# All query tiles choose their keys in sixteen rounds, and the first sparse pairs wait for fewer rotations

**Profiler page.** The page is one execution under the profiler, slowest core; times in us unless marked ns, Lnnn a source line. Parts: engine busy times, 40 slices in busy tenths (PEclk is TensorE's granted clock), DMA queues, the critical chain, the costliest instruction groups (busy, mean ns, idle before and its releaser), DMA issues.

```text
span 1664.3 us, 24669 instructions
## 1 busy us (share of the span) xinstructions
PE 1617.1 (97%) x10008; PEld 1288.3 (77%) x10008; DVE 998.7 (60%) x1501; ACT 713.9 (43%) x1112; POOL 473.9 (28%) x169
## 2 busy tenths in 40 slices
PE   9999999999999998999999999998999999999998
PEld 7778688887777786778888886775678888888887
DVE  4356635786999999984563656977865212222123
ACT  4482433334555467565433333336763322222122
POOL 2221124342000000000344332234773344344332
PEclk9999999999999999999999999999999999999999
DMA  5232012335654554546744342322003333322322
GB/s 177 77 101 76 27 52 80 98 102 144 148 150 122 146 148 114 120 108 212 238 130 139 96 105 58 103 63 85 1 1 101 93 85 102 101 80 81 98 87 85
DMA packets 271382, 172.01 MB, mean 103 GB/s; under 512 B 91931, under 2 KB 249974, under 8 KB 271142
## 3 DMA queue, kind: packets, MB, share of 16 engines
q1 hardware_dynamic: 259664, 150.49, 32.7%
q10 hardware_dynamic: 11158, 18.08, 3.1%
q0 software_dynamic: 448, 1.88, 0.3%
HBM read 144.87 MB, written 16.78 MB: 97 GB/s over the span
## 4 chain that ended last, share of the span: by engine, by line
PE 82%; DVE 10%; SPq 3%; ACT 3%; issue 1%; DMA 1%; ACTq 0%; POOL 0%; DVEq 0%; POOLq 0%
PE PS L743 23%; PE PS L744 23%; PE PS L745 23%; SPq L2954 1%; PE PS L1355 1%; PE PA L972 1%; DVE ring_lo L2151 1%; SPq L2944 1%; PE PS L1343 1%; PE PA L996 1%; PE PA L1305 1%; PE PA L1000 1%; PE PA L1095 1%; PE PA L1097 1%; SPq L2966 1%
## 5 line engine op out<-in xcount | busy, mean ns | idle before, releaser
L2889 POOL TENSOR_TENSOR ring_lo<-ring,ring_hi 128x2048 fp32r<-128x2048 f32 (+2 forms) x90 | 394.8, 4387 | 1099.9 <-ACT ring_hi L1505 1097.3
L1505 ACT ACTIVATE ring_hi<-ring 128x2048 fp32r<-128x2048 f32 (+2 forms) x121 | 221.1, 1828 | 206.7 <-PE PS L745 167.5
L744 PE MATMUL PS<-U3l,ring_hi 128*128 128x512 f32 x352 | 139.9, 397 | 0.0
L743 PE MATMUL PS<-U3h,ring_hi 128*128 128x512 f32 x352 | 139.4, 396 | 0.0
L745 PE MATMUL PS<-U3h,ring_lo 128*128 128x512 f32 x352 | 138.9, 395 | 0.0
L2832 DVE TENSOR_TENSOR SF<-PS,rs 128x512 f32<-128x512 f32 x22 | 15.2, 692 | 162.7 <-PE PS L745 162.7
L743 PE MATMUL PS<-HT5h,ring_hi 128*128 128x512 f32 x256 | 105.5, 412 | 0.0
L745 PE MATMUL PS<-HT5h,ring_lo 128*128 128x512 f32 x256 | 101.4, 396 | 0.0
L744 PE MATMUL PS<-HT5l,ring_hi 128*128 128x512 f32 x256 | 101.2, 395 | 0.0
L2052 ACT ACTIVATE SF<-SF 128x512 f32<-128x512 f32 x22 | 13.9, 632 | 170.7 <-DVE SF L2832 170.7
L2151 DVE TENSOR_TENSOR ring_lo<-ring,ring_hi 128x2048 fp32r<-128x2048 f32 x31 | 70.5, 2287 | 18.8 <-ACT ring_hi L1505 18.6
(11 more groups left out here) (501 smaller groups left out, 4071.3 us busy)
## 6 DMA issues: line engine op xcount, KB each, us to landing
ring<-in_gla_w_in SPq DMA_DIRECT2D x20, 1024.0 KB, 5.2
ring<-in_s_w_in SPq DMA_DIRECT2D x16, 1024.0 KB, 6.1
ring<-in_s_w_glu SPq DMA_DIRECT2D x16, 1024.0 KB, 5.8
ring<-in_w_gate SPq DMA_DIRECT2D x22, 512.0 KB, 4.0
ring<-in_w_up SPq DMA_DIRECT2D x22, 512.0 KB, 5.2
ring<-in_w_down SPq DMA_DIRECT2D x16, 704.0 KB, 4.6
ring<-in_w_in SPq DMA_DIRECT2D x9, 1024.0 KB, 5.8
ring<-in_gla_w_out SPq DMA_DIRECT2D x8, 1024.0 KB, 5.7
```

The source lines that it names most:

```text
L743: pe.matmul(dst, w[0], x[0], start=start, stop=False)
L744: pe.matmul(dst, w[0], x[1], start=False, stop=False)
L1505: act.activation(ring_hi[:, n % NSLOT, 0:plan.size[n]], ring[:, n % NSLOT, 0:plan.size[n]], ACT.Copy)\
L2889: pool.tensor_tensor(ring_lo[:, n % NSLOT, at], ring[:, n % NSLOT, at], ring_hi[:, n % NSLOT, at].bitcast(F32), ALU.subtract).then_inc(wlo ...
```

**Timings so far.**

| | before |
|---|---|
| median of 3 runs | 1665.81 us |
| profiled execution, its time | 1666.11 us |
| its span | 1664.3 us |
| busy: TensorE, VectorE, ScalarE, GpSimd | 97%, 60%, 43%, 28% |
| 1100 to 1150 us: TensorE, VectorE busy | 43.13, 33.96 of 50 us, granted clock 0.93 |
| 1150 to 1200 us: TensorE, VectorE busy | 47.88, 45.73 of 50 us, granted clock 1.00 |

**Task.**

```python
def indexed_sparse_attention(q, k, v, q_idx, k_idx, w_idx, topk):
...
        logits = jnp.einsum('bqhd,bkd->bqhk', qib, k_idx, preferred_element_type=jnp.float32) * idx_scale
        score = jnp.einsum('bqh,bqhk->bqk', wib.astype(jnp.float32), jax.nn.relu(logits))
        score = jnp.where(causal[None], score, -jnp.inf)
        _, sel = lax.top_k(score, topk)
        valid = sel <= qpos[None, :, None]
        k_sel = jax.vmap(lambda kb, ib: kb[ib])(k, sel)
        v_sel = jax.vmap(lambda vb, ib: vb[ib])(v, sel)
        s = jnp.einsum('bqhd,bqkhd->bhqk', qb, k_sel, preferred_element_type=jnp.float32) * scale
        s = jnp.where(valid[:, None], s, -jnp.inf)
        p = jax.nn.softmax(s, axis=-1).astype(v.dtype)
        return jnp.einsum('bhqk,bqkhd->bqhd', p, v_sel)
...
    q_mla = jnp.concatenate([q[..., :MLA_NOPE_DIM], rope(q[..., MLA_NOPE_DIM:], pos)], axis=-1)
...
    q_s = rope(q_s.reshape(b, tp, DSA_HEADS, DSA_HEAD_DIM), pos)
    k_s = rope(k_s.reshape(b, tp, DSA_HEADS, DSA_HEAD_DIM), pos)
```

**Change tried.** Tile 0 now chooses the keys that it keeps, in 16 rounds like the other tiles, so that there are 64 rounds for 50; the sign and the closing step of tile 0 are those of the others. More rounds stand between the index sums and the rotations. TensorE's first pair waits for the 14 rotations up to the sparse keys, and the first MLA pair for all 16. ScalarE evacuates the latent queries ahead of the two copies of the rotary key, the second of which moves behind the first of the next tiles.

```diff
--- before.py
+++ after.py
@@ -619,7 +619,7 @@
         OUT_SPLIT, FIRST_CHOICE = len(PAIRS) - 8, 3
 
 
-        ROUNDS_TO = list(itertools.accumulate([(keys(0) - TOPK) // 8] + [TOPK // 8] * (NPAIR - 1)))
+        ROUNDS_TO = list(itertools.accumulate([TOPK // 8] * NPAIR))
 
         z_dram = nc.dram_tensor("z_gates", (DI, T), F32, kind="Internal").ap()
         g_dram = nc.dram_tensor("glu_parts", (DI, T), F32, kind="Internal").ap()
@@ -1285,8 +1285,9 @@
             def scored(p):
                 kind, i, hp = PAIRS[p]
                 if p == 0:
+                    pe.wait_ge(roped, FIRST_QR)
+                if p == FIRST_MLA:
                     pe.wait_ge(roped, len(ROTATIONS))
-                if p == FIRST_MLA:
                     pe.wait_ge(kr_copied, 2)
                 if p > 0:
 
@@ -1968,16 +1969,17 @@
                 for b in range(2 if i < 2 else 1):
                     m = act.activation(VS[:, 2 * i + b, :], PS[:, 2 * tile.slot + b, :], ACT.Copy, scale=st[:, 2, 2 * i + b:2 * i + b + 1])
                 m.then_inc(slot_free[tile.slot], 1)
+            for i, tile in enumerate(tiles["uqr"]):
+                evac(tile, QR[:, i, :], scale=-MQK ** -0.5)
             act.wait_ge(roped, KEYS_TURNED)
             rotary_keys(0)
-            rotary_keys(1)
-            for i, tile in enumerate(tiles["uqr"]):
-                evac(tile, QR[:, i, :], scale=-MQK ** -0.5)
             for i, tile in enumerate(tiles["uqn"]):
                 act.wait_ge(tile_done, tile.t + 1)
                 act.activation(Qm[0:MNOPE, 2 * i, :], PS[0:64, 2 * tile.slot, 0:T], ACT.Copy, scale=-MQK ** -0.5)
                 act.activation(Qm[0:MNOPE, 2 * i + 1, :], PS[64:P, 2 * tile.slot, 0:T], ACT.Copy, scale=-MQK ** -0.5)\
                     .then_inc(slot_free[tile.slot], 1)
+                if i == 0:
+                    rotary_keys(1)
             for i, tile in enumerate(tiles["ukn"]):
                 act.wait_ge(tile_done, tile.t + 1)
                 for h in range(2):
@@ -2696,11 +2698,7 @@
                 ins.then_inc(acc_used, 1)
                 dve.wait_ge(acc_used, n + 1)
                 if hp == 3 and c0 + w == keys(i):
-                    if i == 0:
-
-                        link(tt(acc_of(i), causal(i), acc_of(i), ALU.subtract))
-                    else:
-                        link(tt(acc_of(i), acc_of(i), causal(i), ALU.subtract))
+                    link(tt(acc_of(i), acc_of(i), causal(i), ALU.subtract))
 
 
 
@@ -2712,13 +2710,9 @@
                     chosen[0] += 1
                     last = chosen[0] == ROUNDS_TO[i]
 
-                    taken_from = acc_of(i)[:, ::-1] if i == 0 else acc_of(i)
                     link(dve.max(top8[:], acc_of(i)))
-                    link(dve.match_replace(out=taken_from, in_to_replace=top8[:], in_values=taken_from, imm_value=TAKEN))
-                    if last and i == 0:
-                        link(ts(acc_of(i), acc_of(i), TAKEN, -LOW, ALU.is_equal, ALU.mult))
-                        link(tt(acc_of(i), acc_of(i), causal(i), ALU.add))
-                    elif last:
+                    link(dve.match_replace(out=acc_of(i), in_to_replace=top8[:], in_values=acc_of(i), imm_value=TAKEN))
+                    if last:
                         link(ts(acc_of(i), acc_of(i), TAKEN, 1.0, ALU.is_equal, ALU.subtract))
                         link(stt(out=acc_of(i), in0=acc_of(i), scalar=LOW, in1=causal(i), op0=ALU.mult, op1=ALU.add))
 
@@ -2746,10 +2740,10 @@
             low("ckv", 0, ssq[:, 0:T2], CKh[:, 0:T2], CKl[:, 0:T2])
             for n in range(12, len(INDEX)):
                 summed_up(n)
-                select(1 if n < 18 else 0)
+                select(1)
                 if n == 15:
                     low_weights(tiles["ks"][0].loads[0])
-            for n, rounds in zip(range(FIRST_QS, len(ROTATIONS)), (3, 3, 3, 3, 2, 2, 2, 1, 1, 0, 0)):
+            for n, rounds in zip(range(FIRST_QS, len(ROTATIONS)), (5, 5, 4, 4, 4, 4, 3, 2, 1, 0, 0)):
                 rotate(n)
                 select(rounds)
```

**Outcome.** About level: a run takes 0.37% more time than it did.

The changed kernel is slower: 1671.33 us, median of 22 runs (1665.85 to 1672.32), beside 1664.14 us for the kernel before in the same comparison. The ratio is 1.0037, with a 95% interval of 1.0028 to 1.0045; it is an estimate from all the runs and not the quotient of the two medians. The profiled execution has a span of 1670.2 us, 5.9 us more than before.

A forecast was written before the change was run, and what follows sets the result against it. VectorE was taken to carry the stretch, with TensorE waiting for it before the first score pair. 2 us won less 0.5 us lost made about 1.5 us, hence 1664 us, range 1660.5 to 1668.5 us.

The forecast's parts named there:

- The added rounds by themselves: On VectorE ahead of the first pair: 14 more rounds of about 0.75 us each, 10.5 us, nearly filling the idle 9.49 us.
- the rotations would end only 0.5 us later: On VectorE ahead of the first pair: with the added rounds nearly filling its idle time, rotations end about 0.5 us later.
- the latent queries' swap would go out 2 us earlier: Ahead of the latent queries' rotation: ScalarE evacuates them before copying the rotary keys, so their swap starts some 2 us earlier.
- its way to a slower time: Latent queries' swap slides with the sparse keys' rotations by 8 to 10 us, VectorE idles: about 1673 us; slower chance 0.08.
- the 2 us won at the first pairs: At pairs 0 to 2: TensorE starts during the last rotation; VectorE's idle 1.75 us before pair 1 and a little more go.
- nothing differs from the fourth pair on: From the fourth pair to the end: the change makes no difference to the time.

**Why the prediction was wrong.**

The forecast was 1664 us, 1.5 us under the 1665.81 us it started from, no change that counts; measured was 1671.33 us beside 1664.14 us, a ratio of 1.0037. **The main cause: 14 more selection rounds ahead of the first score pair overfill VectorE. The rounds (10.5 us) and further waits behind GpSimd that they bring about (4.5 us) add 15.0 us to VectorE's work, where it had 10.4 us of idle time, and in this stretch it falls 4.6 us behind.** Without the added rounds, with the rest of the change left in, the kernel took 1663.82 us, a ratio of 0.9995 to the kernel before.

**The added rounds by themselves were sized right.** The prediction gave each 0.75 us, 10.5 us for 14. In the changed kernel a round on 144 keys is 0.31 + 0.09 + 0.29 us, and they follow each other every 0.75 us.

**The step that failed: that the rotations would end only 0.5 us later.** It set 10.5 us of rounds against 9.49 us of idle time (1.0 us would be left; where the 0.5 comes from is not said) and took the rest of VectorE's chain as fixed. It isn't fixed. VectorE's instructions that read two tensors stood still while GpSimd split weights into a high and a low part: one rotation's first instruction took 5.13 us beside a split of 4.59 us, where it takes 0.69 alone. The kernel before had 10.5 us of such waits in this stretch, the changed kernel 15.0, because with the added rounds other instructions stood beside the splits. The sum from the first of the last eight index sums to the first pair closes: 10.5 us of rounds + 4.5 us of waits - 10.4 us of idle time (9.49 and 0.90) = 4.6 us, and measured is 93.41 - 88.79 = 4.62 us. Counted from the start of the trace the first pair comes 5.47 us later; the other 0.85 us was there already when the stretch began, and is scatter: six traces that are alike up to there begin it between 1045.81 and 1049.23 us.

The Trainium skill, page "SBUF — State Buffer", section "Who interferes with whom", says that a VectorE instruction with two inputs in SBUF contends with a GpSimd instruction that reads SBUF, and not with one that only writes it, and that the later of the two is blocked whole. The traces agree: rounds, which read one tensor each, ran at their usual 0.45 and 0.42 us beside the split of 1089.70 us, the rotation behind them took 2.72 us for 0.69, and a rotation instruction beside GpSimd's memset of 1094.26 us, which only writes, took its usual 0.68 us. By that rule the order of rounds and rotations would move the time without any work changing. It did: with a weight load moved ahead of a swap in both kernels compared, four rounds put ahead of a rotation instead of behind it cut these waits by 5.5 us, brought the first pair 5.6 us forward, and took the ratio from 1.0039 to 1.0007.

**The second step that failed: that the latent queries' swap would go out 2 us earlier.** It went out 3.1 us later. Without the added rounds it did go out 1.8 us earlier, so the new order on ScalarE does what was said; what it could not make up for is that other work came late. SyncE issues swaps and weight loads in one order, and the swap of the rotary key waits for a rotation that VectorE now ended 5.8 us later; the load of the sparse values' weights behind it slid by 5.8 us, and TensorE waited 4.93 us for them instead of 1.65. The prediction saw that a swap may slide with the rotations, as its way to a slower time, but looked at the last swap and not at the weights queued behind an earlier one. By itself this was not what held the kernel: VectorE had no idle time left to wait for the late swap, and with the load issued ahead of the rotary key's swap the kernel took 1671.51 us, a ratio of 1.0039. The late swap is a second path, only 2.3 us shorter than VectorE's. With nine later rounds left out the kernel got to 1667.36 us, a ratio of 1.0022, and with the load moved as well to 1663.03 us, 0.9989.

**The third: that the 2 us won at the first pairs would last.** The prediction counted 2 us, because TensorE no longer waits to start pair 0. Indeed VectorE needed 3.14 us from the first to the third pair instead of 5.53, 2.4 us less. But it held that nothing differs from the fourth pair on. TensorE's new waits, 2.58 us and 1.56 us for VectorE, came right ahead of those pairs, and the granted clock then stood at 0.50, its lower level of 1.2 GHz, until 1152 us. The windows of the changed kernel show it (length, busy us of TensorE, its weight loads, VectorE, ScalarE and GpSimd with the number of instructions, granted clock, DMA share, GB/s):

```profile
1144.00:1152.00 8.00, 7.62 (x40) 5.62 (x39) 4.92 (x24) 4.28 (x15) 4.46 (x8) 0.50 0.00 0
```

and of the kernel before, at its first pairs and then at the same stage:

```profile
1134.00:1138.00 4.00, 3.84 (x12) 2.52 (x14) 2.07 (x7) 1.00 (x5) 0.87 (x2) 0.50 0.60 197
1142.00:1150.00 8.00, 7.18 (x66) 5.26 (x63) 7.20 (x35) 5.68 (x23) 5.38 (x9) 1.00 0.35 119
```

So the kernel before had a stretch at the lower clock too, from 1134 to 1140 us, behind its wait of 2.69 us: it lay on the first two sparse pairs, and the score products of the first took 0.85 us, where they take 0.52 us in the changed kernel. The change moved that stretch to the fourth and the MLA pairs, and it lasts longer there. The score products of one MLA pair took 1.33 us at 0.50 and 0.76 us at full clock. From the third pair to the ninth VectorE needed 14.86 us instead of 12.03, 2.8 us more. So 5.5 - 2.4 + 2.8 = 5.9 us, which is the difference of the two spans. The gain failed without the rounds as well: with the rest of the change alone, the time from the first pair to the end was 528.5 us, beside 528.9 us before. The sum of the spans uses traces of one execution each; that the rest of the kernel is untouched is seen from the time between the first pair and the end, 528.3 to 529.3 us in all eight traces. Less the scatter of 0.85 us it leaves 5.0 us as the price of the change, within the 4.7 to 7.5 us that the interval of the ratio gives.

What stays open: no run kept the clock up at the first eight pairs. That the waits lowered it is read from their order alone, and whether the 2.4 us could be kept by themselves was not tried.

**What to carry to other kernels.**

Work put into an engine's idle time is not free once it moves the engine's other instructions: list what runs on the partner that can block them, and which instructions the trace shows to be held by it, before the idle time is spent. Put work that the trace shows to run unhindered, as the rounds here, beside the other engine's long instructions. And when an engine slips, follow every DMA that waits for it, and what is queued behind that DMA; here weights that had nothing to do with the change came late.

**What the runs showed of the hardware that was not expected.**

- An instruction of VectorE with one tensor input can be held by GpSimd as well: the closing TENSOR_SCALAR of a tile took 1.89 us beside a split where it takes 0.30 us on 272 keys (in the kernel before), and 2.42 us for 0.23 us on 144 keys (with four rounds and the load moved). The maxima and replacements were never held.
- The clock was lower behind another wait of this stretch too: behind TensorE's 4.93 us for weights, a matmul of 512 columns took 0.63 us for 0.39, and the granted clock of 1092 to 1096 us was 0.77.
